# Draining each modulation strip one step earlier on ScalarE, beside a normalisation stage

## What was changed

In ScalarE's step t, after the copy of tile t-1, `copy_out` is now issued for strip t-1 instead of strip t-2. So each strip's copy stands one step earlier in ScalarE's order (steps 1 to 6 instead of 2 to 7). The other engines' orders are the same; the same instructions run.

```diff
@@ -521,9 +521,8 @@
                         root_mean_square(e, i)
                     if before:
                         copy_lo(*before)
-
-                    if e * 2 + i - 1 in strip_of:
-                        beside.copy_out(act, strip_of[e * 2 + i - 1])
+                    if e * 2 + i in strip_of:
+                        beside.copy_out(act, strip_of[e * 2 + i])
                 copy_lo(*LAST)
                 if router:
                     act.wait_ge(routed, tiles)
```

## The program it belongs to

```python
def modulate(x, shift, scale):
    return rms_norm(x) * (1 + scale) + shift

for i in range(DEPTH):                                   # 2
    mod_l = (silu_c @ mod_w[i] + mod_b[i])[:, None, :]   # 1024 latent tokens
    mod_c = (silu_cc @ mod_w[i] + mod_b[i])[None, None, :]   # 256 context tokens
    sh1_l, sc1_l, g1_l, sh2_l, sc2_l, g2_l = jnp.split(mod_l, 6, axis=-1)
    ...
    h_l = modulate(x, sh1_l, sc1_l)
    ...                                                  # pool_mixer or rglru_mixer
    x = x + g1_l * o_l
    x = x + g2_l * expert_choice_ffn(modulate(x, sh2_l, sc2_l), ...)
```

## The kernel as it stood

| | us |
|---|---|
| time, median of 3 (2204.33 to 2205.71) | 2205.42 |
| the profiled execution's own time | 2205.71 |
| its span | 2203.7 |
| TensorE busy | 1923.6 (87%) |
| VectorE busy | 1524.4 (69%) |
| ScalarE busy | 1219.3 (55%) |

### Profiler output for the unedited kernel

One profiled execution on the slowest core, in us unless ns is written; L12 is line 12 of the kernel. 1 busy time (PEld: TensorE's weight loads), 2 busy tenths in 40 slices (PEclk: granted clock), 3 DMA queues, 4 the chain that ended last, 5 costly groups with the idle time before them and its releaser, 6 DMA issues. The chain is left out here.

```text
span 2203.7 us, 29780 instructions
## 1 busy us (share of the span) xinstructions
PE 1923.6 (87%) x11444; PEld 1489.0 (68%) x11444; DVE 1524.4 (69%) x1362; ACT 1219.3 (55%) x1088; POOL 216.2 (10%) x130
## 2 busy tenths in 40 slices
PE   7877699999999999994699897298489999999992
PEld 4654477777777777763477776285268888888882
DVE  1357567767776677762468786525889999999993
ACT  4232455656555565543477767302177777777772
POOL 0000101111111111110001111000001111111100
PEclk9988799999999999997799999598789999999996
DMA  8428778888888888875511211302699999999985
GB/s 323 172 87 331 295 284 286 306 310 298 303 289 306 304 311 290 290 248 172 180 39 34 67 72 39 152 11 87 257 340 387 392 401 392 391 401 392 401 331 172
DMA packets 180917, 558.81 MB, mean 254 GB/s; under 512 B 12063, under 2 KB 35831, under 8 KB 180855
## 3 DMA queue, kind: packets, MB, share of 16 engines
q1 hardware_dynamic: 167415, 516.00, 61.5%
q0 software_dynamic: 13440, 41.95, 7.8%
HBM read 511.78 MB, written 46.14 MB: 253 GB/s over the span
## 5 line engine op out<-in xcount | busy, mean ns | idle before, releaser
L1151 DVE TENSOR_TENSOR moe_w_lo<-row_raw,moe_w_hi 128x2048 fp32r<-128x2048 f32 x192 | 438.9, 2290 | 147.3 <-ACT moe_w_hi L1082 147.3
L1151 DVE TENSOR_TENSOR moe_w_lo<-raw,moe_w_hi 128x2048 fp32r<-128x2048 f32 x192 | 435.9, 2288 | 104.1 <-ACT moe_w_hi L1082 103.9
L1082 ACT ACTIVATE moe_w_hi<-row_raw 128x2048 fp32r<-128x2048 f32 x192 | 367.9, 1916 | 153.9 <-PE moe_y_sum L1007 76.6
L1082 ACT ACTIVATE moe_w_hi<-raw 128x2048 fp32r<-128x2048 f32 x192 | 367.8, 1918 | 122.7 <-PE moe_gate_sum L1007 73.8
L1007 PE MATMUL moe_gate_sum<-moe_w_hi,moe_x_hi 128*128 128x512 f32 x512 | 203.9, 398 | 2.0 <-DVE moe_x_lo L1157 1.7
L1007 PE MATMUL moe_y_sum<-moe_w_hi,moe_h_hi 128*128 128x512 f32 x512 | 202.9, 396 | 2.9 <-DVE moe_h_lo L1162 2.9
L1007 PE MATMUL moe_up_sum<-moe_w_hi,moe_x_hi 128*128 128x512 f32 x512 | 200.9, 392 | 0.0
L1007 PE MATMUL moe_gate_sum<-moe_w_lo,moe_x_hi 128*128 128x512 f32 x512 | 200.7, 392 | 0.0
L1007 PE MATMUL moe_gate_sum<-moe_w_hi,moe_x_lo 128*128 128x512 f32 x512 | 200.6, 392 | 0.0
L1007 PE MATMUL moe_y_sum<-moe_w_hi,moe_h_lo 128*128 128x512 f32 x512 | 200.2, 391 | 0.0
L1007 PE MATMUL moe_y_sum<-moe_w_lo,moe_h_hi 128*128 128x512 f32 x512 | 199.9, 390 | 0.0
(11 more groups left out here) (265 smaller groups left out, 3239.8 us busy)
## 6 DMA issues: line engine op xcount, KB each, us to landing
raw<-in_moe_w_up SPq DMA_DIRECT2D x122, 1024.0 KB, 8.9
row_raw<-in_moe_w_down SPq DMA_DIRECT2D x96, 1024.0 KB, 9.1
row_raw<-in_moe_w_gate SPq DMA_DIRECT2D x90, 1024.0 KB, 8.8
raw<-in_mod_w SPq DMA_DIRECT2D x48, 1024.0 KB, 8.0
raw<-in_moe_w_gate SPq DMA_DIRECT2D x38, 1024.0 KB, 9.5
raw<-in_moe_w_down SPq DMA_DIRECT2D x32, 1024.0 KB, 8.9
raw<-in_lru_w_in SPq DMA_DIRECT2D x8, 1024.0 KB, 8.7
row_raw<-in_moe_w_up SPq DMA_DIRECT2D x6, 1024.0 KB, 15.0
```

Source lines behind the costliest of these rows:

```text
L1082: nc.scalar.activation(w_hi[place][:], ring.raw[(static(e, t) + LEAD) % ring.PLACES][:], ACT.Copy)\
L1151: nc.vector.tensor_tensor(w_lo[place][:], ring.raw[(static(e, t) + LEAD) % ring.PLACES][:], w_hi[place][:].bitcast(F32), ALU.subtract).the ...
```

## Expected

ScalarE was taken to set the pace, replaced by a three-engine loop: 10 us over five steps, less 0.5 us for step 7's copy, plus 5 to 6 us for low clock, about 15 us: 2220.0 us (2214.5 to 2226.5).

## Timing with the edit

New time over old: 1.0103, so slower.

| | before | after |
|---|---|---|
| time, median (4 runs each) | 2205.57 us | 2229.49 us |
| ratio after/before | | 1.0103, 95% interval 1.0089 to 1.0117 |
| the profiled execution's own time | 2205.71 | 2226.06 |
| its span | 2203.7 | 2224.1 |
| the stage `norm1a`, first squares to the next stage's first weights | 58.10 | 79.84 |

The change makes the kernel about 23 us slower. The stage alone is 21.7 us longer in the traces. It is measured from the start of the first squares to that of `lru_w_hi`, the next stage's first weights, before the change

The account below looks back on a forecast made before the run.

Parts of the forecast that it names:

- a loop through three engines: In steps 2 to 6, squares, transposes, turn, product and copy replace ScalarE's own chain: about 7.3 us a step instead of 5.3.
- strip 0 is free: Strip 0's copy was expected to cost nothing, since it falls into an idle stretch ahead of step 2.
- five steps pay: Steps 2 to 6 were to pay 10 us together, at 2.0 us more a step at the fast clock.
- step 7 gives its copy back: Step 7 no longer holds a strip's copy and was to give back 0.5 us.
- The loop at the fast clock: Steps 2 to 6: about 7.3 us a step instead of 5.3, 2.0 us more in each.
- the 2.97 us from squares to transposes: First term of the loop: transposes start 2.97 us after ScalarE's squares, read in the kernel before.
- The low clock: TensorE idles more between pieces; two or three of five steps at some 2.6 us more, put at 5 to 6 us.
- The 3.19 us that stood for a slow product: TensorE's product where the clock is low, 3.19 us instead of 1.90, used in estimating a slow step.
- The way to the other side: TensorE runs ahead, product done before ScalarE's copy; time stays at 2205 us; chance of no change within 0.2% 0.06.

## Afterwards

### Why the prediction was wrong in its size

The forecast was slower, 2220.0 us (2214.5 to 2226.5); the kernel with the change took 2229.49 us, outside the range.

All of it happens in the stage `norm1a`, in steps of one tile each. In step t ScalarE squares tile t and copies one strip of `mod_w`'s product out of PSUM. TensorE transposes tile t, turns the strip copied last into columns (the turn) and computes the next strip (the product). The low clock is a granted clock of 0.50, 1.2 GHz, and the fast one is 1.00, 2.4 GHz.

**The main cause, as measured.** With the change ScalarE, in step t, waits to copy a strip whose product TensorE computes in the same step, behind the transposes of tile t, and those need ScalarE's squares of that very step. The wait was 0 us in five of the six steps before (0.34 us in the other). After the change it was 3.75 to 4.69 us in steps 2 to 6, and a step of 5.26 us became one of up to 10.06 us. The stage grew by 21.7 us, from 58.10 to 79.84: 6.4 us are the loop itself and 15.4 us the low clock in it, since with TensorE's wait filled by matmuls that nothing reads the stage took 64.48 us at the fast clock. With the product and the turn put ahead of the transposes, and all else as changed, the kernel took 2205.92 us (ratio to before 0.9990, interval 0.9980 to 1.0001), and the wait was gone from step 2 on.

**The direction and the loop: right.** The prediction said that a loop through three engines replaces ScalarE's own chain, that strip 0 is free, that five steps pay and that step 7 gives its copy back. All of that is in the trace: strip 0's copy ends before the load that ScalarE waits for anyway has landed, steps 2 to 6 are 3.4 to 4.8 us longer, step 7 is 0.48 us shorter, and nothing of the sum is absorbed behind the stage.

**The loop at the fast clock: somewhat too large.** It was put at 7.3 us, 2.0 us more than before in each of five steps. With three filler matmuls in TensorE's wait, which held the clock at 1.00, it measured 6.78 us, 1.5 us more. The term that was too large is the 2.97 us from squares to transposes, read in the kernel before. There the scaled tile was ready at 1051.55 (its scaling began at 1050.80 and took 0.75 us), but the transposes started at 1052.08, when TensorE's own product made room:

```profile
1050.24 1.90 PE L253 MATMUL mod_rows<-raw,silu_c 128*2 128x512 f32 x16
```

With the fillers in place it is 2.50 us from the squares at 1046.51 to the transposes at 1049.01, and in the changed kernel it is the same 2.50 us (1071.23 to 1073.73).

**The low clock: the step that failed.** The prediction put two or three of the five steps at the low clock and 2.6 us on each, 5 to 6 us together. Measured, it is 15.4 us. (Two or three steps of 2.6 us are 5.2 to 7.8 us, so the 5 to 6 us were also at the low end of their own terms; with 7.8 us the forecast would still have been some 7 us too low.) Both factors were too small. First the number of steps: three of the five were at a granted clock of 0.50 throughout (four when the changed kernel ran again), and the other two had 0.65 and 0.69 on average, with products of 3.59 us all the same. Against the same steps with the fillers, the five were 2.9, 2.3 and three times 3.3 us longer. Second the size: 10.05 us at the low clock against 6.78 at the fast one is 3.3 us a step, since the transposes took 1.97 us instead of 1.09, the turn 1.71 instead of 0.95 and the product 3.59 instead of 1.90, one behind the other. The 3.19 us that stood for a slow product came from a stretch with an average clock of 0.60, so it was itself partly fast.

The two misses in size went against each other: the loop was put 3.1 us too high (9.5 us with step 7's copy taken off, against 6.4) and the clock some 10 us too low. So part of the clock's error was hidden, by luck.

The error in kind was to treat the clock as a chance that hits some steps. In the kernel before it was mixed, 0.60 to 1.00 from step to step, and TensorE's waits were mixed too (none to 1.4 us in steps 3 to 6). The loop repeats one and the same wait of 3.07 us in steps 3 to 6. In step 3 the transposes behind it still took 1.09 us, at the fast clock, and the product behind them took 3.59 us; from step 4 on the clock was at 0.50 without a break (from step 3 on when the kernel ran again). The fillers show that this is cause and not company. They filled the gap and nothing else, the clock stayed at 1.00 and the steps at 6.78 us. The Trainium skill, "TensorE: Matmul & The Clock Gate", section "What's actually happening", puts it as "the default state is throttled, and activity releases the throttle"; the trace agrees, with 0.50 in every steady step of the loop and 1.00 once the wait was filled.

**The way to the other side: rightly held small.** It was that TensorE runs ahead and has the product ready when ScalarE reaches the copy. That needs the product to be free of this step's squares, and in the change it isn't. It is just what came about when the product was issued ahead of the transposes. Even then the stage was only 1.1 us shorter than before, and the kernel's ratio (0.9980 to 1.0001) doesn't show a gain clear of noise.

**What stays open.** Between the runs the rest of the kernel differs by up to 5 us (1122.7 to 1127.6 us from the next stage's first weights to the end, in the five traces; the kernel before has 1123.5). In the two long ones (1126.9 and 1127.6 us) the granted clock was 0.74 in the stretch from 420 to 560 us behind the stage, against 0.78 or 0.79 in the three others; why, no run shows. Nor was the kernel before run with its clock held up. So the 15.4 us say what the low clock costs in the loop; what it costs in the kernel before is not known.

### What to carry to other kernels

When an engine is to take a result earlier in its order, follow what the producer must have done before it, on every engine: if this leads back to something that the taker itself does in the same step, the step becomes as long as the sum of the loop (here 6.78 us at the fast clock instead of 5.26). The cure may lie in the producer's order: here the same early copy was free once TensorE issued the product ahead of the transposes. And a loop in which TensorE waits as long as here, 3.07 us in every step, has to be costed at the low clock in every step, not in some, because the same gap comes back each time. That holds for this gap and these matmuls only: with waits of about 1.3 us between its pieces TensorE ran at 1.00 in two steps of the kernel before. Read each of its pieces from rows that are wholly at one level.

### What the runs showed of the hardware

More work on TensorE made it faster where it mattered: with 2.84 us of matmuls that nothing reads, in a gap of 3.07 us, a product went from 3.59 us to 1.90, the step from 10.05 us to 6.78, and the kernel from 2229.49 us (2232.6 when it ran again) to 2212.66. In the loop without them the granted clock stayed at 0.50 for three and, when the kernel ran again, four steps on end, although TensorE's records fill 6.99 of 10.05 us there; the slow clock itself makes them so long, since the same pieces take less than 4.1 us at the fast one. So TensorE's busy time has to be read beside its granted clock.
